# Tile 2's attention turned before its norm is known, in a two-block kernel on one Trainium2 core

## What was changed

`("at", 2)` joins `PLAIN`. So for tile 2's attention:

- the gained row is written to the buffer `junk`, and TensorE transposes that with plain transposes before the norm exists; ScalarE takes its second squares behind the copies of the turned row instead of ahead of them;
- the norm's reciprocal root is spread over all partitions by one small product and a copy (`spread`), and VectorE multiplies it into q, k and the pooled input as it empties their banks; q and k were emptied by ScalarE before;
- the forget gate's product moves from ahead of the q, k, v, u products to behind the first two of them;
- its softplus on VectorE is cut into three units (`fsoft`, `more`, `softened`) with other units between them, instead of one that waits for ScalarE's Exp and Ln in place;
- the idle products ahead of the turn go from 14 to 2, and six stand ahead of the first q product.

The `spread` product of tile 2 takes a bank of the ring "hi", where that of tile 3 has bank 6.

```diff
--- before.py
+++ after.py
@@ -46,9 +46,9 @@
 ARENA = 18144
 AHEAD_GATES = (4, 3, 2)
 GATE_BUFFERS = (4, 3, 2)
-IDLE = {("at", 2): 14, ("at", 3): 2}
+IDLE = {("at", 2): 2, ("at", 3): 2}
 AHEAD = 2
-PLAIN = (("at", 3), ("fd", 3),)
+PLAIN = (("at", 2), ("at", 3), ("fd", 3))
 SPARE = 6
 WARM = 5
 DEPTH = {0: 2, 2: 3, 3: 3}
@@ -513,7 +513,10 @@
         if s3 == 0:
             if plain:
                 fgate()
-                pl.hold(("spread", ("at", t0)), 6, ("dve", "spread", ("at", t0)))
+                if t1 == NT:
+                    pl.hold(("spread", ("at", t0)), 6, ("dve", "spread", ("at", t0)))
+                else:
+                    pl.take(("spread", ("at", t0)), "hi", ("dve", "spread", ("at", t0)))
                 pl.add("spread", ("at", t0), p=0.3, v=vc(128))
                 yield True
                 for s_ in range(2):
@@ -2526,8 +2529,11 @@
                             *[m[f"sq{i}"][:] for i in range(3)], "f", t0)
                     if kind == "softened":
                         softplus_done(*soft)
-                        w.wait_ge(*pe.at("cb2", 2, 7))
-                        e.tensor_tensor(past(3), past(2), lf[:, 2, :], ADD).then_inc(*dve.up())
+                        if t0 == 2:
+                            e.tensor_tensor(past(2), lf[:, 0, :], lf[:, 1, :], ADD).then_inc(*dve.up())
+                        else:
+                            w.wait_ge(*pe.at("cb2", 2, 7))
+                            e.tensor_tensor(past(3), past(2), lf[:, 2, :], ADD).then_inc(*dve.up())
                         dve.mark("softplus", ("f", t0))
                         continue
                     w.wait_ge(*pe.at("fgate", t0))
@@ -2545,8 +2551,6 @@
                         softplus_begun(*soft)
                         continue
                     softplus(*soft)
-                    if t0 == 2:
-                        e.tensor_tensor(past(2), lf[:, 0, :], lf[:, 1, :], ADD).then_inc(*dve.up())
                     dve.mark("softplus", ("f", t0))
 
                 elif kind == "fkeep":
@@ -2724,6 +2728,8 @@
 
 
                     plain = place_of(t)[0] in PLAIN
+                    if plain:
+                        w.wait_ge(*pe.at("turn", turned, len(turn_args(turned)[0]) - 1))
                     for half in range(2):
                         g = bank[pl.bank["gain", t, half][0]]
                         w.wait_ge(*pe.at("gain", t, half))
```

## The computation

```python
def rmsnorm_2(x, g):
    y = xf * lax.rsqrt(jnp.mean(xf * xf, axis=-1, keepdims=True) + EPS)
    return (y * g.astype(jnp.float32)).astype(x.dtype)

def second_block(x, norm1_g, w_in, b_forget, ...):
    h = rmsnorm_2(x, norm1_g[layer])            # x: 512 x 1024, itself ln_final's norm of block one
    proj = jnp.einsum('bsd,de->bse', h, w_in[layer])
    q, k, v, f_logit, u = ...                   # 512, 512, 512, 8 and 512 columns
    log_f = jax.nn.log_sigmoid(f_logit + b_forget)          # the softplus of the diff
    attn = forgetting_attention(q, k, v, log_f)             # 8 heads of 64; logits + c[q] - c[k], causal
    pool = multiscale_pool(u, w_pool, pool_scale)           # trailing-window means per channel group
    x = x + concat(attn, pool) @ w_out
    h2 = rmsnorm_2(x, norm2_g[layer])
    x = x + (silu(h2 @ w_gate) * (h2 @ w_up)) @ w_down
    return rmsnorm_2(x, final_g)
```

## Where the time went without the edit

| | before |
|---|---|
| median of 3 runs | 2412.58 us (2407.94 to 2416.5) |
| the profiled execution: its own time, its span | 2409.5 us, 2407.7 us |
| PE busy | 2163.7 us (90%) |
| VectorE (DVE) busy | 1509.2 us (63%) |
| ScalarE (ACT) busy | 639.0 us (27%) |
| GpSimd (POOL) busy | 1016.4 us (42%) |
| mean DMA | 345 GB/s |
| mean granted clock of PE | 0.956 |

### Profiler output for the unedited kernel

The page is one execution under the profiler, slowest core; times in us unless marked ns, Lnnn a source line. Parts: engine busy times, 40 slices in busy tenths (PEclk is TensorE's granted clock), DMA queues, the critical chain, the costliest instruction groups (busy, mean ns, idle before and its releaser), DMA issues.

```text
span 2407.7 us, 29349 instructions
## 1 busy us (share of the span) xinstructions
PE 2163.7 (90%) x10850; PEld 1514.5 (63%) x10850; DVE 1509.2 (63%) x3509; ACT 639.0 (27%) x1797; POOL 1016.4 (42%) x1028
## 2 busy tenths in 40 slices
PE   8999999999999999889797774389889999999998
PEld 7999886666666788777552263133366655446695
DVE  3442159999999737985828298920077868877321
ACT  7673235555555413000200010010122000001310
POOL 0000003555565411463657765757644647662000
PEclk9999999999999999899899987689998999999999
DMA  6666747999999896999999999999999999998484
GB/s 246 212 224 223 275 186 244 382 387 372 365 374 350 315 372 254 394 405 414 411 411 408 409 373 410 410 359 410 411 379 351 412 412 412 412 412 361 155 336 163
DMA packets 191983, 831.37 MB, mean 345 GB/s; under 512 B 21456, under 2 KB 21712, under 8 KB 160096
## 3 DMA queue, kind: packets, MB, share of 16 engines
q0 software_dynamic: 147456, 536.94, 57.0%
q1 hardware_dynamic: 43808, 290.72, 31.9%
q10 hardware_dynamic: 576, 1.84, 0.2%
HBM read 827.31 MB, written 2.10 MB: 344 GB/s over the span
## 4 chain that ended last, share of the span: by engine, by line
PE 60%; DVE 17%; DMA 11%; POOL 5%; ACT 3%; issue 3%; DVEq 0%; ACTq 0%; POOLq 0%
PE ps L1166 59%; DVE rows L2689 10%; POOL rows L1138 5%; DMA rows<-in_pv,eidxT 5%; DMA rows<-in_pu,eidx 5%; DMA wr<-in_wgate 1%; DVE arena L2242 1%; ACT arena L1693 0%; DVE rows L2156 0%; PE ps L1303 0%; PE ps L1551 0%; DVE rows L2154 0%; DVE junk L2430 0%; DVE wb L2495 0%; DVE rows L2242 0%
## 5 line engine op out<-in xcount | busy, mean ns | idle before, releaser
L1138 POOL DMA_INDIRECT rows<-in_pu,eidx x512 | 484.6, 947 | 843.9 <-DVE arena L2242 361.3
L1166 PE MATMUL ps<-arena,wr 128*128 128x128 f32 (+4 forms) x3968 | 763.5, 352 | 21.2 <-DVE arena L2345 9.7
L1166 PEld LDWEIGHTS ps<-arena,wr 128*128 128x128 f32 x3968 | 601.8, 193 | 163.7 <-issue 20.1
L2689 DVE CUSTOM_DVE_ANT_0 rows<-rows,ps 128x1024 f32<-128x1024 f32 x512 | 601.3, 1217 | 44.3 <-DMA rows<-in_pu,eidx 40.1
L1138 POOL DMA_INDIRECT rows<-in_pv,eidx x256 | 287.6, 1123 | 193.5 <-DVE h L2713 107.9
L1166 PE MATMUL ps<-hT,wr 128*128 128x128 f32 (+2 forms) x1600 | 351.2, 381 | 8.6 <-DVE xx L2539 6.9
L1166 PEld LDWEIGHTS ps<-hT,wr 128*128 128x128 f32 x1600 | 253.9, 193 | 102.4 <-issue 7.7
L1138 POOL DMA_INDIRECT rows<-in_pv,eidxT x256 | 244.0, 953 | 128.6 <-issue 67.4
L1166 PE MATMUL ps<-rows,wz 128*32 128x512 f32 x1024 | 215.1, 624 | 48.8 <-DMA rows<-in_pv,eidxT 47.6
L1166 PE MATMUL ps<-wr,arena 128*128 128x256 f32 (+2 forms) x704 | 180.8, 412 | 0.0
L2713 DVE SCALAR_TENSOR_TENSOR h<-rows,wgt,h 128x1024 f32<-128x1024 f32 x132 | 169.1, 1281 | 10.6 <-DMA rows<-in_pv,eidx 9.6
(11 more groups left out here) (398 smaller groups left out, 2262.1 us busy)
## 6 DMA issues: line engine op xcount, KB each, us to landing
wr<-in_wg SPq DMA_DIRECT2D x48, 1024.0 KB, 6.1
wr<-in_wgu SPq DMA_DIRECT2D x33, 1024.0 KB, 8.2
wr<-in_wgate SPq DMA_DIRECT2D x24, 1024.0 KB, 7.5
wr<-in_wso SPq DMA_DIRECT2D x24, 1024.0 KB, 7.9
wr<-in_wq SPq DMA_DIRECT2D x16, 1152.0 KB, 7.6
wr<-in_wsc SPq DMA_DIRECT2D x16, 1024.0 KB, 6.6
wr<-in_wqku SPq DMA_DIRECT2D x15, 1024.0 KB, 8.1
wr<-in_wdn SPq DMA_DIRECT2D x14, 1024.0 KB, 7.9
```

Source lines behind the costliest of these rows:

```text
L1138: e.indirect_dma_start(ring[slot_of[i]], None, A[table], bass.IndirectOffsetOnAxis(ap=index[:, t, k:k + 1], axis=0)).then_inc(gathered[slo ...
L1166: return e.matmul(o, l, r, start=start, stop=stop, skip_group_check=True)
L2689: e.tensor_tensor_reduce(row, row, wide[:], 1.0, 0.0, MUL, ADD, dots[:, k:k + 1]).then_inc(*dve.up(*u))
```

## Measured

The changed kernel takes 2415.16 us (median of 42 runs, 2407.67 to 2421.69), the kernel before 2410.85 us (42 runs, 2406.01 to 2419.02). The time lies inside the forecast range of 2401 to 2418 us; the direction is the other one.

The account below looks back on a forecast made before the run. VectorE was taken to set the pace after tile 2's turn: 2.0 us for urow plus 3.0 of waits less 2.3 of added work, 2.7 us sooner at 1800. Most reaches the end: 2410.0 us from 2412.58, range 2401 to 2418.

Parts of the forecast that it names:

- faster by 2.7 us at the first pooling copy: Sum of the terms, placed at 1800 us: 2.0 + 3.0 - 2.3 = 2.7 us sooner.
- within 0.3% as thought likeliest: Whole kernel: time changes by at most 0.3%, chance 0.66; faster by more had 0.19, slower by more 0.15.
- The earlier turn wins 2.0 us for `urow`: Tile 2's turn: starts some 4 us earlier, but VectorE begins emptying urow only 2 us sooner, the rest lost waiting for banks.
- The forecast 7.3 us: Tile 2's turn: emptying of urow begins about 7.3 us after the gain's multiply, against 9.4 us before.
- VectorE loses waits of 3.0 us for Exp and Ln: Tile 2's softplus: VectorE loses the 1.48 us wait for Exp and one for Ln estimated as equal, 3.0 us.
- VectorE sets the pace after the turn: After tile 2's turn: VectorE sets the pace, busy 14.96 of the 16.00 us before 1800, TensorE 11.29.
- Eight multiplies and a copy cost 2.3 us: VectorE in tile 2: eight multiplies of q and k at 0.25 us each plus the spread's copy add 2.3 us.
- Most of it reaches the end: Behind 1800 us: TensorE has no gap and DMA engines are full, so most of 2.7 us reaches the end, 2410.0 us.
- The way to slower: Before urow's product: an unfilled pause brings low clock into q and k products; with tile 3's rows gathered later, 2420 us.

## Afterwards

### Why the prediction was wrong

The main cause: turned before its norm is known, tile 2's attention lost on two engines more than its earlier turn won. TensorE paused 2.78 us for ScalarE's squares and then ran at half clock, and VectorE had q and k to empty in the order of its queue, behind a spread of the norm over all partitions that came late. With both taken away (the squares ahead of ScalarE's copies of the turned row, and q and k emptied by ScalarE, which leaves the norm out of them) the kernel took 2406.9 us, 0.9977 of before (0.9964 to 0.9989), against 1.0019 (1.0012 to 1.0025) with both in it. The squares ahead alone gave 1.0015 (1.0003 to 1.0027), ScalarE's emptying alone 1.0005 (0.9989 to 1.0020). Neither alone is told from the changed kernel by its time; in the traces each brings the first pooling copy 7 us sooner.

The prediction said faster by 2.7 us at the first pooling copy of tile 2 (the first copy that VectorE makes for its pooling), and most of that at the end. In the trace that copy came 6.1 us later, counted from the gain's multiply that opens the turn (37.41 against 31.31 us). That the measured 2415.2 us still lies inside the forecast 2401 to 2418 us, and within 0.3% as thought likeliest, is owed to the width of the range and not to the sum under it. Step by step:

- **The earlier turn wins 2.0 us for `urow`** (tile 3's input row times its gain, which VectorE's dots read)**: wrong, 0.5 us.** The queue was seen rightly: `urow`'s product waits for PSUM's banks 6 and 7 until the squares are done, which stand behind the copies. The squares ended 4.8 us after the multiply began, where 4.7 was taken from tile 3. The missed part is the product, taken at 2 us and measured at 3.78 us, since the clock had fallen in the pause. (The forecast 7.3 us holds 0.6 us more than its two terms, 4.7 and 2, add up to.) With the squares ahead of the copies the product took 2.05 us and VectorE began to empty `urow` 5.27 us after the multiply, against 8.88 in the changed kernel and 9.38 before.
- **VectorE loses waits of 3.0 us for Exp and Ln: right in itself, and of no use.** They were 1.48 and 1.35 us, and went. But between `urow` and the pooling copy VectorE waited 5.72 us for TensorE instead: 3.12 us for the spread, 0.30, 0.54 and 0.27 us for q and k products, and 1.49 us for a k product. This is the largest step that failed: the forecast had counted waits taken away and put at nothing the new ones that an in-order queue gets when it has to take each product from TensorE. With the squares ahead of the copies (clock at 1.00) those waits were 2.62 us.
- **VectorE sets the pace after the turn: not where the change acts.** The prediction read that from 1784 to 1800 us. From the first q product to the pooling copy (1764.29 to 1784.79 us before) TensorE was busy 20.50 of 20.50 us and VectorE 17.29. So TensorE had no slack there for a lower clock or a wait of its own.
- **Eight multiplies and a copy cost 2.3 us: right, 2.42 us.** Singly they take 0.29 us. The Trainium skill, "VectorE: DVE Perf Modes", in its section on the errata of TRN2, has 120 cycles plus one for each element at 0.96 GHz for a source in PSUM, an estimate of 0.26 us for 128 elements; the traced 0.29 us is a little above it.
- **Not foreseen: one dot more.** 14 dots stand between `urow` and the pooling copy instead of 13, at 1.14 us from one to the next, since the plan places them by the cost of the units, which the change altered.

So -0.5 for `urow`, +2.42 of multiplies, +2.89 of waits (5.72 less 2.83) and 1.29 of the dot and small operations make the 6.1 us.

- **"Most of it reaches the end": right, with the other sign.** From the end of tile 2's attention to tile 3's multiply it was 366.9 us before and 366.8 us after. Nothing behind it absorbed the loss. The reason that the prediction gave fits only in part: in 1816 to 1836 us before, TensorE was busy 19.12 of 20.00 us and the DMA share was 0.83. Between the pooling copy and the first head 1.3 us came back (20.99 us before, 19.65 us after, with 7 dots there instead of 9). In the heads another 2.3 us were lost in the traced execution (first head to last transposes 28.85 us before, 31.16 us after), where the clock was at 0.50 before as well. Over the eight traces this part falls in two groups: 30.6 to 31.8 us in the four that have 12 dots in it, 28.3 to 29.5 us in the four that have 11, and the longest has the lowest mean clock (0.62), the shortest the highest (0.70). Which of the two sets it is not tested. Tile 3's attention and what follows it took 1.5 us longer in the trace, and 2.5 us longer in the kernel before with only q and k moved to VectorE, so this is likely not of the change.
- **The way to slower was named, and came in part.** The prediction had it that the pause before `urow`'s product, no longer filled by idle products, would bring the low clock into the q and k products. The pause did bring it: 6.1 us at 0.50, but over `urow`'s product and the idle products behind it. The q products met a second low stretch, 3.5 us at 0.54. Twelve idle products (whose results nobody reads) in the pause kept the clock at 1.00 there and brought the first q product 2.9 us sooner, but the second low stretch stayed, and the time, 1.0017 (1.0008 to 1.0025), can't be told from the changed kernel's. The end was 2415.2 us, not 2420 us.

VectorE's emptying alone is not to blame either. In the kernel before, q and k emptied by VectorE moved the pooling copy by 1.1 us and the time by 0.10% (-0.01% to 0.22%), as the wait for Exp took up part of the work. In the changed kernel the emptying also depends on the norm's spread: TensorE's third q product waits 0.80 us for a bank until the spread is out, and there the clock fell a second time. With the squares first already, taking it away, and with it the norm in q and k and one dot ahead of the pooling copy, was worth 0.38%. How much of the time is the low clock, how much the pause and how much VectorE's waits is not parted further.

The Trainium skill, "TensorE: Matmul & The Clock Gate", in "What's actually happening", has a gate that gives the array 1.2 or 2.4 GHz by how busy it has been. The traces agree on the two rates: stretches cut to their bounds show 0.50 and 1.00. They agree on the pause too, as filling it kept the clock at 1.00; but in tile 2's heads the clock stood at 0.50 with TensorE busy 22.33 of 23.20 us, so the busy time of a profile does not tell the rate. What a low stretch costs is read from rows: 16 matmuls went from 1.95 to 3.78 us.

### What to carry to other kernels

Before work is moved ahead of the value it waits for, write out the queue of each engine with what now stands behind what: the early step was free, but the squares slid behind eight copies, and the copies of q and k slid into VectorE's queue, where each waits for its product and holds up what stands behind it. Where TensorE gets a new pause, price the products behind it at half clock too. And if an edit moves several things, look for the one order that keeps the win: with the squares ahead of them the copies ended 1.5 us later, which nothing waited for, and `urow` came 3.6 us sooner in the trace.

### What was unexpected of the hardware

- A pause of 2.78 us brought TensorE to 0.50 for 6.1 us in the changed kernel, and to 0.50 for about 3 us in the same kernel with q and k emptied by ScalarE. A pause of 0.80 us at the spread, behind 16 matmuls of 8 columns and the spread's own, was followed by a low stretch in the changed kernel and with the longer pause filled, and by none with the squares ahead of the copies, at the same products. The kernel before had a pause of 1.71 us ahead of its transposes and kept 1.00. Why the same pause ends differently stays open.
- In tile 2's heads (the products of its attention heads) TensorE ran at 0.50 for over 20 us though it was busy 22.33 of 23.20 us (changed kernel):

```profile
1821.80:1845.00 23.20, 22.33 (x81) 17.39 (x81) 14.74 (x37) 6.40 (x17) 7.86 (x9) 0.50 0.68 215
```

So a high busy time does not by itself show a full clock; what ends that stretch stays open.
- The same order of products in tile 3's attention had a full clock throughout in the trace of before, and a short low stretch in the other seven traces, one of them of the kernel before with only tile 2's q and k moved to VectorE. A difference of 1.5 us between single traces can be this.
